# Score products of the recurrence regrouped, and values projected by token, in a hybrid decoder layer on eight cores

**Trace summary.** The page is one execution under the profiler, slowest core; times in us unless marked ns, Lnnn a source line. Parts: engine busy times, 40 slices in busy tenths (PEclk is TensorE's granted clock), DMA queues, the critical chain, the costliest instruction groups (busy, mean ns, idle before and its releaser), DMA issues.

```text
span 2614.6 us, 43856 instructions; the slowest of 8 cores (2604.5 to 2614.6 us)
## 1 busy us (share of the span) xinstructions
PE 2517.9 (96%) x15089; PEld 1353.2 (52%) x15089; DVE 1194.1 (46%) x2083; ACT 887.6 (34%) x1408; POOL 377.6 (14%) x553
## 2 busy tenths in 40 slices
PE   6999999999978899999999999999999999999997
PEld 4757575666643444444444544544544544544573
DVE  1242423333243453654654654644744644654624
ACT  2112121111114234454354354354364363353220
POOL 1010101011030010210310301301301301301201
PEclk9999999999988999999999999999999999999999
DMA  9959664546588964465444544444355344444431
GB/s 192 156 135 154 171 81 85 81 65 113 82 253 178 238 199 154 138 189 197 143 141 137 146 147 141 134 165 154 105 163 168 105 154 154 121 164 133 158 106 57
DMA packets 121860, 376.29 MB, mean 144 GB/s; under 512 B 18688, under 2 KB 37248, under 8 KB 118528
## 3 DMA queue, kind: packets, MB, share of 16 engines
q1 hardware_dynamic: 90368, 276.78, 33.2%
q0 software_dynamic: 31280, 96.71, 21.4%
HBM read 360.70 MB, written 95.68 MB: 175 GB/s over the span
## 4 chain that ended last, share of the span: by engine, by line
PE 89%; DMA 3%; DVE 2%; SPq 2%; issue 1%; ACT 1%; POOL 0%; POOLq 0%; ACTq 0%; DVEq 0%
PE ps L471 24%; PE ps L475 24%; PE ps L486 23%; PE ps L517 5%; PE ps L657 4%; PE ps L528 4%; PE ps L461 2%; DMA row<-xin 1%; DMA xs<-xin 1%; PE ps L588 1%; DVE lf L1212 1%; DMA S0f<-st_in 1%; PE ps L618 1%; PE ps L617 1%; SPq L1788 1%
## 5 line engine op out<-in xcount | busy, mean ns | idle before, releaser
L471 PE MATMUL ps<-Xu,ring 128*128 128x512 bf16 x1584 | 379.6, 383 | 13.6 <-DMA ring<-scr_w13a 8.6
L475 PE MATMUL ps<-Xu,ring 128*128 128x512 bf16 x1584 | 376.1, 380 | 0.0
L486 PE MATMUL ps<-Wbig,hT 128*128 128x512 bf16 x1584 | 353.4, 379 | 0.0
L1172 DVE TENSOR_TENSOR hT<-tg,ps 128x512 bf16<-128x512 f32 x198 | 136.0, 687 | 338.7 <-PE ps L475 281.6
L486 PE MATMUL ps<-Wbig,hTp 128*128 128x512 bf16 x1320 | 289.1, 379 | 0.0
L475 PE MATMUL ps<-Xp,W13R 128*128 128x320 bf16 x1760 | 276.1, 300 | 0.2 <-issue 0.2
L471 PE MATMUL ps<-Xp,W13R 128*128 128x320 bf16 x1760 | 276.1, 300 | 0.0
L1172 DVE TENSOR_TENSOR hTp<-silp,ps 128x320 bf16<-128x320 f32 x220 | 106.9, 488 | 357.7 <-PE ps L475 357.7
L475 PEld LDWEIGHTS ps<-Xu,ring 128*128 128x128 bf16 x1584 | 155.6, 98 | 189.3 <-issue 4.1
L471 PEld LDWEIGHTS ps<-Xu,ring 128*128 128x128 bf16 x1584 | 150.1, 98 | 187.5 <-issue 25.5
L486 PEld LDWEIGHTS ps<-Wbig,hT 128*128 128x128 bf16 x1584 | 151.8, 98 | 170.7
(11 more groups left out here) (175 smaller groups left out, 2506.0 us busy)
## 6 DMA issues: line engine op xcount, KB each, us to landing
ring<-scr_w13b SPq DMA_DIRECT2D x176, 512.0 KB, 3.6
ring<-scr_win SPq DMA_DIRECT2D x92, 512.0 KB, 4.4
ring<-scr_w13a SPq DMA_DIRECT2D x44, 512.0 KB, 4.4
x1d<-row SPq DMA_DIRECT2D x33, 512.0 KB, 4.3
row<-x1d POOLq DMA_DIRECT2D x33, 512.0 KB, 4.5
x2d<-row SPq DMA_DIRECT2D x33, 512.0 KB, 4.9
row<-x2d POOLq DMA_DIRECT2D x33, 512.0 KB, 5.1
y<-row SPq DMA_DIRECT2D x33, 512.0 KB, 4.9
```

The costliest lines, as they stand in the source:

```text
L471: i = e.matmul(P[:, 0:hi - lo], lhsT=W[:, o + kc * 256:o + kc * 256 + 128], rhs=X[:, kc, lo:hi], start=(kc == 0), stop=(kc == 7))
L475: i = e.matmul(P[:, 0:hi - lo], lhsT=W[:, o + kc * 256 + 128:o + kc * 256 + 256], rhs=X[:, kc, lo:hi], start=(kc == 0), stop=(kc == 7))
L486: i = e.matmul(P[:], lhsT=H[:, j, m * 128:(m + 1) * 128], rhs=Wbig[:, j * 1024 + h * 512:j * 1024 + (h + 1) * 512], start=(j == 0), stop=( ...
L1172: e.tensor_tensor(out=dst, in0=bufs[SILB[kg]][:, 0:N], in1=ps[BANK[ku]][:, 0:N], op=ALU.mult).then_inc(v_d.h, v_d.t(ku))
```

**Starting point.**

| | before |
|---|---|
| median of 3 runs (lowest to highest) | 2616.69 us (2616.39 to 2617.05) |
| the profiled execution's own time | 2616.16 us |
| its span on the slowest core (all cores) | 2614.6 us (2604.5 to 2614.6) |
| TensorE matmul busy | 2517.9 us (96%) |
| VectorE, ScalarE, GpSimd busy | 1194.1, 887.6, 377.6 us (46%, 34%, 14%) |
| mean granted TensorE clock | 0.990 to 0.991 of full speed on all cores |
| chain that ended last, by engine | PE 89%, DMA 3%, DVE 2%, SPq 2%, issue 1%, ACT 1% |

**Task.**

```python
qa, ka, va, hq, hf, hi, hg = jnp.split(h @ w_in, offs, axis=-1)
# attention: window 128, 8 query heads, 2 key/value heads of 64
s = einsum('bnqhgd,bnkhd->bnhgqk', qb, kb) * ATTN_SCALE      # + ALiBi, mask, sink
o = einsum(softmax(s), v)                                     # v = the va columns, by token
# recurrence, per chunk of 64 tokens, 4 heads of 128
b = cumsum(logf)
o = einsum('bthk,bhkv->bthv', q * exp(b), S)
a[t, s] = sum_k q[t, k] * k[s, k] * exp(b[t, k] - b[s, k])    # s <= t
o = o + einsum('bhts,bshv->bthv', a, v)
S = exp(b_last) * S + einsum('bshk,bshv->bhkv', k * exp(b_last - b), v)
```

**Modification.** In `rec_a` the four full score products are issued first and then the four half ones. The values are projected by token, with the activations as the stationary operand, 128 columns to a product; ScalarE copies them from PSUM straight into `Vaug` at step 2. The tile `vaT`, its transposes (`v_tr`) at step 3 and their eviction at step 4 are gone.

```diff
-    vaT = at_off("vaT", HOFF + 5 * 1024, [128, 512], BF16)
...
+            def vrows(key):
+                R = slotp((u, "kv"))[0]
+                P = dense(key, a_d)
+                for m in range(N // 128):
+                    for kc in range(8):
+                        i = e.matmul(P[:, m * 128:(m + 1) * 128], lhsT=X[:, kc, m * 128:(m + 1) * 128], rhs=R[:, kc * 256 + 128:kc * 256 + 256],
+                                     start=(kc == 0), stop=(kc == 7))
+                i.then_inc(p_d.h, p_d.t(key))
...
-                fm((u, "va"), "kv", 1)
+                vrows((u, "va"))
...
         def pv(u, m):
             if m == 0:
-                e.wait_ge(a_t.h, a_t["v", u])
+                e.wait_ge(a_d.h, a_d[u, "va"])
...
             for h in range(4):
                 e.matmul(ps[YB][:, h * 128:(h + 1) * 128], lhsT=kt[:, h, t0:t0 + 128], rhs=hq[:, h, t0:t0 + 128], start=True, stop=True)
+            for h in range(4):
                 i = e.matmul(ps[YB][64:128, h * 128 + 64:(h + 1) * 128], lhsT=kt[:, h, t0 + 64:t0 + 128], rhs=q1o[:, h, m, :], start=True, stop=True)
             i.then_inc(p_m.h, p_m.t((u, "A", m)))
...
-        def v_tr(u):
-            bank(TB, a_t, ("v", u))
-            e.wait_ge(a_d.h, a_d[u, "va"])
-            for m in range(1 if u == 0 else 4):
-                i = e.transpose(psb[TB][:, m * 128:(m + 1) * 128], vaT[:, m * 128:(m + 1) * 128], identb[:])
-            i.then_inc(p_t.h, p_t.t(("v", u)))
...
-                copy_d((u, "va"), vaT[:, 0:N], P((u, "va"))[:, 0:N])
+                if u == 0:
+                    e.wait_ge(g_m.h, g_m["ones"])
+                copy_d((u, "va"), Vaug[:, 1:1 + NB, :, 0:64], P((u, "va"))[:, 0:N].rearrange("p (m g d) -> p m g d", m=NB, g=2))
...
-            if s == 4 and 1 <= u < NU:
-                e.wait_ge(p_t.h, p_t["v", u])
-                e.copy(out=Vaug[:, 1:5, :, 0:64], in_=psb[TB][:, 0:512].rearrange("p (m g d) -> p m g d", m=4, g=2)).then_inc(a_t.h, a_t.t(("v", u)))
```

More of the change, by code:

```diff
@@ L676, in prompt_steps @@
         def prompt_steps(u, s):
-            if s == 3 and 1 <= u < NU:
-                v_tr(u)
             w = who(u, s, 12)
@@ L704, in sample_steps @@
         def sample_steps(s):
-            if s == 3:
-                v_tr(0)
             if s == 6:
@@ L1040, in sample @@
         def sample(s):
[L1041 to L1044, removed]
             if s == 7:
```

**After the run.** New time over old: 0.9944, so faster.

The changed kernel is faster: the ratio to the kernel before is 0.9944 (95% interval 0.9930 to 0.9957), which on 2616.9 us is 2602 us, 14.7 us less (11 to 18). That lies inside the predicted range of 2590 to 2607, 5 us above the predicted 2597. Disturbed executions are left out of every ratio and median here; with them the median of all six would be 2673 us.

The account below looks back on a forecast made before the run. TensorE was taken to bound the kernel around the score products. From 2616.7 us, 19 us for the score steps and 0.5 us for the values were subtracted, giving 2597 us, with a range of 2590 to 2607.

Parts of the forecast that it names:

- Changing between the 128\*128 and the 128\*64 shape is what cost the time: Score steps: each change between full and half product shape costs about 0.1 us, paid eight times before and twice afterwards.
- the overwriting: Rival at the half score products: overwriting a just-written bank is slow; with values at half pace, near 2622 us; no own chance.
- About 0.6 us saved in each of 32 steps, 19 us: Score steps on TensorE: each falls from 1.22 us to 0.55 to 0.67, saving 19 us over 32 steps.
- the terms of the new step: Regrouped score step: 4 x 0.056 full, 4 x 0.03 to 0.056 half, 2 x 0.1 to 0.12 changes: 0.55 to 0.67 us.
- that case: Score steps: only the half products stay at 0.15 us; about 9 us saved, 2607 us; no own chance given.
- What they shed there comes off the end: TensorE around the score products: no wait before or after the scores, so time saved there shortens the whole run.
- The values projected by token are worth next to nothing: Value projection: products lose 0.05 us per unit, spared transposes and copy meet waits; worth 0 to 3 us over eight units.
- The 0.5 us taken for it: Values' part: the saving booked in the sum, out of 0 to 3 us over eight units.

**Why the prediction was right, and where it was 5 us short.**

The prediction was that the kernel would take 2597 us; it takes 2602 (ratio 0.9944, 0.9930 to 0.9957), within the range given. The main cause of the gain is the one forecast: full and half score products no longer alternate between two array shapes. A score step fell from 1.22 to 0.56 us by it, which was worth more than predicted on TensorE, and part of it didn't reach the end, which the prediction missed.

- **Changing between the 128\*128 and the 128\*64 shape is what cost the time: right.** The prediction read the 0.15 us between starts, against 0.056 and 0.03 us in runs of one shape, as 0.1 us for each change of shape. After the change full products start 0.056 us apart and the first half one 0.149 us behind the last of them; the half ones start 0.052, 0.032 and 0.032 us apart, and the next product comes 0.128 us later: the changes cost 0.09 us going in and about 0.12 us behind it (0.02 after the first half product, 0.10 after the last), once each per step instead of four times each. With both products in the 128\*128 shape, still alternating and still overwriting (a quarter of the scores gets wrong values by it), the step took 0.34 us instead of 1.22, so it wasn't the overwriting. The Trainium skill (TensorEngine Tiling (Array Packing), Key Properties) states that "Changing tiling mode (not just tile) drains the TensorE"; these runs fit it, with 0.09 and 0.12 us per change, but don't show that the drain is what takes the time: the load of the half product's operand differed as well (0.106 to 0.113 us for 64 columns, 0.098 us for 128).
- **About 0.6 us saved in each of 32 steps, 19 us: slightly small.** The step fell from 1.22 to 0.56 us, 0.66 us, which makes 21.1 us. Two sums around it were off: the terms of the new step add up to 0.69 us at the top and not 0.67, and full products alone falling from 0.15 to 0.056 us would save 4 x 0.094 us in 32 steps, 12 us and not 9, so that case would have ended at 2605 us and not 2607. Neither moves the forecast.
- **"What they shed there comes off the end": this is the step that failed.** The prediction held that TensorE runs from product to product around the scores. That is so at three of the four score steps of a unit. At the other one, block 1's at step 12, TensorE needs a PSUM bank two groups of products later, and VectorE frees it only after mask products that wait for ScalarE's exponentials. This chain starts at transposes ahead of the score products and wasn't shortened. The wait was 0.27 us before and 0.93 us after: all 0.66 us of that step came back as waiting, eight times, 5.3 us. The prediction looked for waits beside the score step it had read and didn't follow VectorE's order behind it. With VectorE's eviction of that bank moved ahead of the mask products the wait vanished, and the kernel took 2592.2 us (ratio to before 0.9907, 0.9890 to 0.9925).
- **The values projected by token are worth next to nothing: right.** The 32 short products cost 1.79 us, as estimated; the four transposes (0.22 us) stood in front of a wait for ScalarE's copy of qT, which grew from 1.33 to 1.50 us; the spared copy of 0.6 us on ScalarE lay before a point where ScalarE waits for TensorE, a wait that grew from 0.16 to 0.65 us, and TensorE's next wait is 1.32 us before and after. The values' part alone gave a ratio of 0.9997 (0.9987 to 1.0007). The 0.5 us taken for it was not there.

The sum as measured: 24 steps of 0.66 us are 15.8 us, and the distance between equal points of neighbouring units fell from 188.95 to 186.97 us, 1.98 us in each of eight units, which is the same 15.8. The regrouping alone has this distance too, and gave a ratio of 0.9929 (0.9912 to 0.9947). The measured 14.7 us (11 to 18) fits. The forecast of 19.5 us came as near as it did because two errors pulled apart: the saving per step was 2 us too small in all, the loss of 5.3 us was left out. What within a change of shape takes the time, the array's or the operand load's part, was not tried.

**What to carry to other kernels.**

Issue small products of one array shape together: on a saturated TensorE each change between shapes showed as about 0.1 us, more than the 0.03 to 0.056 us that the products themselves need, and where a neighbouring product can be widened to the common shape even that goes (here the widened product overwrote scores that are needed, so it is no repair as it stands). Before booking a saving on the busiest engine, look at the next place where it needs a buffer back from another engine, and ask whether that engine's chain starts behind the saved work or ahead of it; if ahead, the saving turns into waiting there as soon as that chain has no slack left (here a wait of 0.27 us was there already, so all 0.66 us were lost), and the order of the other engine's list is the thing to change. A wait that a list of waits leaves out shows in the distance between starts. Work taken away right in front of a wait (here 0.16 us per unit) is worth nothing until the wait's own chain is shortened.

**What the runs showed of the hardware.**

Products with 128 columns, whose stationary operand changes with each, ran at 0.056 us in the by-token projection (32 in 1.79 us): the same TensorE time for the same work as 512-column products within 4%, so quartering the moving size cost next to nothing here. The Trainium skill (TensorE: Matmul & The Clock Gate, Back-to-back issue gap) gives 81 ns as the sustained spacing of such pairs of weight load and product and 56 ns as that of an isolated one; the trace shows 56 ns over 32 of them in a row, and for products of 512 columns 216 ns (1.73 us for eight) where the section has 131 ns for the sustained case. The measurement decides: in this kernel the isolated figure holds for the stream, at a granted clock of 1.00 in those stretches.

A product of 64 columns in the full 128\*128 shape took 0.03 us, as much as one in the 128\*64 shape among its like (0.032 us), though it writes twice the rows, and it spares the changes: with one shape throughout, the whole step ran in 0.34 us against 0.56.
